# Hybrid mixer block: projection fill counts, ScalarE and VectorE order, and four-quadrant against two-quadrant small matmuls in the RWKV-7 stage

## The chip, the cores and the metric

The kernel runs on one core of one Trainium2 chip. The metric is the device time of one execution in microseconds (us), as the median of several runs.

## The reference, cut to what matters

One layer: RMSNorm and one input projection, three mixers side by side, an output projection, and a squared-ReLU MLP. All in float32, 1024 frames of 1024 features.

```python
h = rmsnorm(x, pre_mix_g)
proj = h @ w_in                      # (1024, 1024) @ (1024, 3216)
sb_in, rw_in, gla_in = split(proj)
o_sb, o_rw, o_gla = stick_breaking(sb_in), rwkv7_time_mix(rw_in), gla(gla_in)
x = x + rmsnorm(concat(o_sb, o_rw, o_gla) @ w_out)
x = x + rmsnorm(relu(rmsnorm(x) @ w_ff1) ** 2 @ w_ff2)
```

RWKV-7, six heads of 64, is the part that matters here:

```python
a, decay = sigmoid(a0 + ad @ a_up), exp(-exp(log_w))
kk = normalise(k * k_k); a_vec, b_vec = -kk, kk * a
S = S * w_t + (S @ a_t) b_t + v_t k_t        # per frame
y_t = S @ r_t                                # then group norm, bonus, gate
```

## The kernel before, in words

`front` computes the input projection and the whole RWKV-7 mixer in one block in which each engine has its own instruction stream, written out by hand. GLA, stick-breaking attention and the rest (`back`) follow; they start when `front` has ended, and the change does not touch them.

**Projection.** 52 blocks of 128 columns or fewer, 26 for each half of the frames. A block is 8 steps, and a step is three 128x128 by 128x512 matmuls (float32 as high and low parts, L1093). Ahead of each half stand 8 turning steps (L1079): TensorE transposes x, ScalarE takes the high part (`take_high`, L440), VectorE the low part (`take_low`, L688), and a turning step waits for the low part of the one two before it. In all 432 steps. For each block GpSimd makes the low part of the weights, ScalarE copies the result out of PSUM (`take_block`) and issues the load of the third block on and the store of the last, and blocks of the RWKV columns are then shifted by VectorE (`shift_block`). Both engines do it in `serve(i, label)`, which holds the engine at that place of its stream until every block that ends by that label has been taken.

**Fill.** The first 88 steps run in a row; the other 344 are the fill of the RWKV-7 stage. The table `FILL` says how many steps TensorE does at each label (`fill(i, label)`), for each of the four windows i = 0 to 3 of 256 frames; p1 to p6 are those of the preparation ahead of window 0. Since TensorE takes its instructions in order, a wait of a small matmul holds all that stands behind it.

**Preparation of a window.** TensorE `low_rank(k, "w")`, `low_rank(k, "a")` (L1122) from `low`, after `low_done(half)` has run tanh and sigmoid over that half of it (L468, L469); ScalarE `early(k)`: sigmoids and squares; TensorE `norms(k)` (L1132); VectorE `early_norms` (L768), `cumulate` (L776, L778); ScalarE `late(k)`: Ln and Exp of the norms (L520, L522), then three Exps; VectorE `keys` (L784, L787), `bvec` (L792), `amod`, `avec`, `kmod`, `btilde`, `ktilde`, `rk_product` (L796 to L818), `rtilde` (L822). Then TensorE `bonuses` (L1142) and the transposes `turn`. The preparation of window i+1 runs inside `core(i)`; only that of window 0 stands alone.

**A window** (`core(i)`): scores (L1197), then `diag` goes by DMA to another layout, VectorE inverts 16x16 blocks in 30 small instructions (`invert`, L843, L847), a DMA brings them back, and VectorE writes them into R (L948). Meanwhile TensorE does labels e, f, g1, g2, g3, `norm(i-1)` (L1170, which waits for `normed(i-1)` and `early_norms(i+1)`) and h. Then the doubling from 16 to 64 (below called the z part): six calls z32, rt16, r32, rt32, z64, r64 of 24 float32 products of 64x64 each, with fill z1 to z4 between; ScalarE copies z32, rt16, rt32, z64 out of PSUM, VectorE adds r32, r64 to R. After it come `gu`, MT/KW, Y1, the scan of four steps, and labels t1 to t3.

In the kernel before all six calls are `crossed`: the loops run over unit, row half c and then head h, and for h = 1 the product goes from row half c to the other column half, so that four neighbouring matmuls use the four 64x64 quadrants of the array and the two heads write two banks. Both heads are waited for ahead of the first matmul. `square` (L1210, used for `wv`) finishes head 0 and then head 1, with row half c always going to column half c: two quadrants in turn, and a wait for each head by itself.

Of the kernel before, what the change touches and what calls it, by code (L numbers as in the profile page):

```python
# [92 lines left out]
def front(nc, con, args, proj, mixed, levels_d):  # L93
# [8 lines left out]

    ident, col = con["ident"], con["col"]
    NG, NU, W, JC = 2, 6, 256, 4
    UN = T // W
# [15 lines left out]
    for h in range(NH):  # L121
# [5 lines left out]
    FILL = {"p1": (6,), "p2": (6,), "p3": (16,), "p4": (14,), "p5": (3,), "p6": (3,),  # L127
# [27 lines left out]
    with ExitStack() as st:  # L155
# [262 lines left out]
        def _(act):  # L418
# [97 lines left out]
            def late(k, first, then):  # L516
                b = BT[k % 2]
                first()
                act.wait_ge(s("norm_kept"), k + 1)
                act.activation(b[:], b[:], ACT.Ln).then_inc(s("ln"), 1)  # L520
                act.wait_ge(s("ln"), k + 1)
                act.activation(b[:], b[:], ACT.Exp, scale=-0.5).then_inc(s("rn"), 1)  # L522
                act.wait_ge(s("cumx"), k + 1)
                act.activation(AT[k % 2][:], AT[k % 2][:], ACT.Exp, scale=-DECAY).then_inc(s("ex"), 1)
                if k >= 2:

                    act.wait_ge(s("m_rk"), (k - 1) * NG)
                act.activation(KT[k % 2][:], RT[k % 2][:], ACT.Exp, scale=DECAY).then_inc(s("en"), 1)
                if k:
                    act.wait_ge(s("wc"), k)  # L530
                act.activation(ep[:], RT[k % 2][:], ACT.Exp, scale=-DECAY).then_inc(s("ep"), 1)
                then()
# [34 lines left out]
            def core(i):  # L567
# [12 lines left out]
                if i < LAST:  # L580
                    early(i + 1)
                    serve(i, "g1")
                    late(i + 1, lambda: root_y(i - 1) if i else None, lambda: serve(i, "g2"))
                else:
                    for label in ("e", "f", "g1"):
                        serve(i, label)
                    root_y(i - 1)
                    serve(i, "g2")
# [36 lines left out]
                if i < LAST:  # L625
                    take_turned("a", i + 1)
                    take_turned("b", i + 1)
                    serve(i, "t2")
                    take_turned("k", i + 1)
                    take_turned("v", i + 1)  # L630
                    serve(i, "t3")
                    if i == 0:
                        low_done(1)
# [12 lines left out]
            for n in range(NRW):  # L646
                take_block(n)
                if n + 2 < NRW:
                    weight_high(n + 2)
                if 2 <= n < 2 + XH:  # L650
                    square_x(XH + n - 2)
                if 3 <= n < 3 + XH:
                    root_x(XH + n - 3)
                if n == 7:
                    low_done(0)
# [17 lines left out]
        def _(dve):  # L673
# [217 lines left out]
            def core(i):  # L891
# [43 lines left out]
                if i:  # L935
                    variance(i - 1)
                invert(i)
                serve(i, "e", "f")
                if i:
                    normed(i - 1)  # L940
# [3 lines left out]
                serve(i, "g1", "g2", "g3")  # L944
# [8 lines left out]
                if nxt:  # L953
                    keys(i + 1)
                    bvec(i + 1)
# [101 lines left out]
        def _(pe):  # L1057
# [122 lines left out]
            def core(i):  # L1180
# [33 lines left out]
                def crossed(name, left, right, needs, there):  # L1214

                    n = ORDER.index(name)
                    for h in range(NG):
                        grp("t_" + ORDER[n - 2], h)
                        for need in needs:
                            grp("t_" + need, h)  # L1220
                    for u in range(NU):
                        for c in range(2):
                            for h in range(NG):
                                at, to = (c, c ^ h) if there else (c ^ h, c)
                                m = pe.matmul(bank_of(name, h)[CH[to], chunk(u)], left(h, u)[CH[at]],
                                              ident[CH[at], CH[at]] if right is None else right(h, u)[CH[at]],
                                              start=True, stop=True)
                                if u == NU - 1 and c == 1:
                                    m.then_inc(s("m_" + name), 1)

                def slot(name):
                    return lambda h, u: slots[name][:, h, u, :]
# [35 lines left out]
                crossed("z32", slot("lo32"), slot("R"), ("ld", "r16"), True)  # L1268
                fill(i, "z1")
                crossed("rt16", slot("R"), None, ("r16",), True)  # L1270
                crossed("r32", slot("s3"), slot("s0"), ("z32", "rt16"), False)
# [3 lines left out]
                crossed("rt32", slot("R"), None, ("r32",), True)  # L1275
                crossed("z64", slot("lo64"), slot("R"), ("r32",), True)
                fill(i, "z3")
                crossed("r64", slot("s3"), slot("s0"), ("z64", "rt32"), False)
# [1364 lines left out]
```

## Time and profile before

| what | us |
|---|---|
| median of 3 runs | 1683.12 (1682.62 to 1685.9) |
| the profiled execution | 1682.62 |
| its span | 1680.6 |
| TensorE (PE) busy | 1501.4 (89%) |
| VectorE (DVE) busy | 742.9 (44%) |
| ScalarE (ACT) busy | 535.4 (32%) |
| GpSimd (POOL) busy | 275.8 (16%) |

### The profile page before, as it was taken

Reading aid. Unit: us, or ns where it says so; the run is one execution under the profiler, and the core shown is the slowest. Engines: PE = TensorE matmul, PEld = TensorE weight load, DVE = VectorE, ACT = ScalarE, POOL = GpSimd, SP = SyncE. Lnnn points to the kernel's source line nnn. Section 1 sums busy time; section 2 is a strip of 40 time slices with the busy share of each in tenths; the row PEclk is TensorE's granted clock in tenths of the full one; section 3 lists DMA queues with packets and bytes.
Section 4 is the critical chain, followed back from the end, with each engine's and each line's share of the span. In section 5 each row is a group of like instructions: output and inputs, shape, how many; then the busy total and the mean of one; then the engine's idle time right before and its main releaser. Section 6 shows DMA issues by size and latency. Waiting matters only on the chain. (4 is left out here: it accounts for less than half of the span.)

```text
span 1680.6 us, 24815 instructions
## 1 busy us (share of the span) xinstructions
PE 1501.4 (89%) x10033; PEld 1158.9 (69%) x10033; DVE 742.9 (44%) x1164; ACT 535.4 (32%) x945; POOL 275.8 (16%) x288
## 2 busy tenths in 40 slices
PE   5989989897986473899898999999999999999997
PEld 4877677675764352544457878888888888888876
DVE  6356323838442681544726542424242423333336
ACT  4433312324221432667745330303121212212122
POOL 4545334122221000434510010000000000000000
PEclk9999999799997585899999999999999999999999
DMA  5545324213223003230224240111111111102014
GB/s 174 148 128 144 92 65 119 75 47 102 64 61 116 0 0 86 65 88 1 69 65 168 88 137 15 63 37 62 37 62 37 38 62 37 62 23 77 25 37 175
DMA packets 132975, 124.13 MB, mean 74 GB/s; under 512 B 19885, under 2 KB 111210, under 8 KB 132890
## 3 DMA queue, kind: packets, MB, share of 16 engines
q1 hardware_dynamic: 86384, 92.89, 17.8%
q10 hardware_dynamic: 46506, 30.04, 6.4%
q8 instruction: 61, 1.00, 0.2%
q14 instruction: 24, 0.20, 0.0%
HBM read 98.07 MB, written 24.84 MB: 73 GB/s over the span
## 5 line engine op out<-in xcount | busy, mean ns | idle before, releaser
L1788 DVE TENSOR_TENSOR bk_acc<-bk_acc,all_ps_b 128x512 f32<-128x512 f32 x128 | 88.0, 688 | 285.2 <-PE all_ps_b L1871 285.2
L1848 PE MATMUL all_ps_b<-all_hH,bk_w1L 128*128 128x512 f32 x512 | 200.2, 391 | 5.0 <-PE all_ps_b L1871 2.1
L1871 PE MATMUL all_ps_b<-bk_w2H,all_gL 128*128 128x512 f32 x512 | 200.0, 391 | 2.5 <-DVE all_gL L1778 2.5
L1871 PE MATMUL all_ps_b<-bk_w2L,all_gH 128*128 128x512 f32 x512 | 199.8, 390 | 0.0
L1871 PE MATMUL all_ps_b<-bk_w2H,all_gH 128*128 128x512 f32 x512 | 199.7, 390 | 0.0
L1848 PE MATMUL all_ps_b<-all_hH,bk_w1H 128*128 128x512 f32 x512 | 199.4, 389 | 0.0
L1848 PE MATMUL all_ps_b<-all_hL,bk_w1H 128*128 128x512 f32 x512 | 199.2, 389 | 0.0
L1093 PE MATMUL fr_ps_F<-fr_hH,fr_wL 128*128 128x512 f32 (+1 forms) x416 | 174.3, 419 | 0.0
L1093 PE MATMUL fr_ps_F<-fr_hH,fr_wH 128*128 128x512 f32 (+1 forms) x416 | 164.4, 395 | 0.8 <-issue 0.8
L1093 PE MATMUL fr_ps_F<-fr_hL,fr_wH 128*128 128x512 f32 (+1 forms) x416 | 164.5, 395 | 0.0
L1618 ACT CAST bk_w2H<-all_raw 128x1024 fp32r<-128x1024 f32 x32 | 32.8, 1047 | 354.6 <-PEq L1876 351.7
L402 POOL TENSOR_TENSOR fr_wL<-fr_raw,fr_wH 128x1024 fp32r<-128x1024 f32 (+1 forms) x52 | 125.3, 2411 | 37.0 <-ACT fr_wH L448 33.6
L1848 PEld LDWEIGHTS all_ps_b<-all_hH,bk_w1L 128*128 128x128 f32 x512 | 96.1, 188 | 28.0 <-issue 6.7
L1871 PEld LDWEIGHTS all_ps_b<-bk_w2H,all_gL 128*128 128x128 f32 x512 | 96.4, 188 | 23.0 <-DVE all_gL L1778 2.9
L1871 PEld LDWEIGHTS all_ps_b<-bk_w2L,all_gH 128*128 128x128 f32 x512 | 96.5, 189 | 20.1
L1871 PEld LDWEIGHTS all_ps_b<-bk_w2H,all_gH 128*128 128x128 f32 x512 | 96.5, 189 | 20.1
L1848 PEld LDWEIGHTS all_ps_b<-all_hH,bk_w1H 128*128 128x128 f32 x512 | 96.1, 188 | 20.2
L1848 PEld LDWEIGHTS all_ps_b<-all_hL,bk_w1H 128*128 128x128 f32 x512 | 96.1, 188 | 19.7
L1093 PEld LDWEIGHTS fr_ps_F<-fr_hH,fr_wL 128*128 128x128 f32 (+1 forms) x416 | 77.4, 186 | 24.3 <-issue 5.0
L398 POOL CAST fr_wH<-fr_raw 128x1024 fp32r<-128x1024 f32 (+1 forms) x42 | 45.6, 1086 | 285.2 <-PE fr_ps_F L1093 274.1
L1776 DVE CAST all_gH<-bk_rect 128x512 fp32r<-128x512 f32 x64 | 27.3, 427 | 147.0 <-ACT bk_rect L1670 147.0
L1093 PEld LDWEIGHTS fr_ps_F<-fr_hH,fr_wH 128*128 128x128 f32 (+1 forms) x416 | 77.6, 187 | 19.2 <-issue 0.3
(338 smaller groups left out, 2403.7 us busy)
## 6 DMA issues: line engine op xcount, KB each, us to landing
fr_raw<-in_w_in ACTq DMA_DIRECT2D x37, 512.0 KB, 4.2
bk_raw<-in_w_ff SPq DMA_DIRECT2D x32, 512.0 KB, 4.4
all_raw<-in_w_ff SPq DMA_DIRECT2D x32, 512.0 KB, 4.9
projected<-fr_stage ACTq DMA_DIRECT2D x39, 256.0 KB, 4.4
fr_raw<-in_w_in SPq DMA_DIRECT2D x13, 512.0 KB, 4.2
fr_xt<-in_x SPq DMA_DIRECT2D x8, 512.0 KB, 5.0
bk_acc<-in_x SPq DMA_DIRECT2D x8, 512.0 KB, 3.4
x_after_mixers<-bk_acc SPq DMA_DIRECT2D x8, 512.0 KB, 2.6
```

The source lines that it names most:

```text
L398: pool.tensor_copy(wH[b][:, :, 0:wd], raw[b][:, :, 0:wd]).then_inc(s(f"w_high{b}"), 1)
L402: pool.tensor_tensor(wL[b][:, :, 0:wd], raw[b][:, :, 0:wd], wH[b][:, :, 0:wd].bitcast(F32), ALU.subtract).then_inc(s(f"w_low{b}"), 1)
L1093: m = pe.matmul(F[b][0:wd, :], w[b][:, k, 0:wd], a[:, k, :], start=(k == 0 and q == 0), stop=(k == KB - 1 and q == 2))
L1618: act.copy(w2H[:, i, :], raw2[i % 2][:]).then_inc(w2_high, 1)
L1776: dve.tensor_copy(gH[:, i, hs], g32).then_inc(g_high, 1)
L1788: dve.tensor_tensor(acc[:, j, ds], acc[:, j, ds], ybank[g % 4][:], ALU.add).then_inc(collected, 1)
L1848: m = pe.matmul(bank[s][h][:], w[s][:, k, :], a[:, k, hs], start=(k == 0 and q == 0), stop=(k == KB - 1 and q == 2))
L1871: m = pe.matmul(ybank[g % 4][:], a[:, i, ts], w[:, i, ds], start=(i == 0 and q == 0), stop=(i == FB - 1 and q == 2))
```

## The change

It does five things, all in `front`:

1. Other counts in `FILL`. Steps ahead of window 0: 48 become 29. Window 0's g1, g2, g3: 16, 16, 16 become 40, 40, 20, and most of its later labels shrink; window 0 still ends with step 304. In windows 1 and 2 g2 and g3 are 4 and 5 for 2 and 3, and t1 is 4 for 3. In window 3 g1 to g3 are 4, 4, 5 for 6, 6, 6, t1 is 4 for 3 and t2 is 2 for 7.
2. `low_done(0)` runs after the last of the first ten blocks instead of within their loop; `low_done(1)` runs ahead of `early(2)` in window 1 instead of at the end of window 0.
3. In `late`, Ln and Exp of the norms come ahead of `first()`, which is `serve(0, "p3")` for window 0 and `root_y` later.
4. On VectorE `variance` moves behind `invert`; `normed`, `keys` and `bvec` move between g1 and g2, ahead of the write of R (L948).
5. The six calls of the z part become `square` or `turned`, which has the loops of `square` with the identity as moving operand.

```diff
-    FILL = {"p1": (6,), "p2": (6,), "p3": (16,), "p4": (14,), "p5": (3,), "p6": (3,),
-            "a": (5, 2, 2, 2), "b": (4, 1, 1, 1), "c": (4, 1, 1, 1), "d": (4, 1, 1, 1),
-            "e": (6, 2, 2, 2), "f": (6, 2, 2, 2), "g1": (16, 4, 4, 6), "g2": (16, 2, 2, 6), "g3": (16, 3, 3, 6),
+    FILL = {"p1": (2,), "p2": (3,), "p3": (6,), "p4": (12,), "p5": (3,), "p6": (3,),
+            "a": (6, 2, 2, 2), "b": (4, 1, 1, 1), "c": (4, 1, 1, 1), "d": (4, 1, 1, 1),
+            "e": (8, 2, 2, 2), "f": (8, 2, 2, 2), "g1": (40, 4, 4, 4), "g2": (40, 4, 4, 4), "g3": (20, 5, 5, 5),
             "h": (3, 1, 1, 1), "z1": (2, 1, 1, 1), "z2": (2, 1, 1, 1), "z3": (2, 1, 1, 1), "z4": (2, 1, 1, 1),
-            "u": (10, 2, 2, 2), "m": (10, 2, 2, 2), "n": (8, 1, 1, 1),
-            "s0": (4, 1, 1, 1), "s1": (4, 1, 1, 1), "s2": (4, 1, 1, 1),
-            "t1": (20, 3, 3, 3), "t2": (12, 2, 2, 7), "t3": (8, 2, 2, 99)}
+            "u": (4, 2, 2, 2), "m": (4, 2, 2, 2), "n": (3, 1, 1, 1),
+            "s0": (2, 1, 1, 1), "s1": (2, 1, 1, 1), "s2": (2, 1, 1, 1),
+            "t1": (10, 4, 4, 4), "t2": (8, 2, 2, 2), "t3": (7, 2, 2, 99)}
...
             def late(k, first, then):
                 b = BT[k % 2]
-                first()
                 act.wait_ge(s("norm_kept"), k + 1)
                 act.activation(b[:], b[:], ACT.Ln).then_inc(s("ln"), 1)
                 act.wait_ge(s("ln"), k + 1)
                 act.activation(b[:], b[:], ACT.Exp, scale=-0.5).then_inc(s("rn"), 1)
+                first()
...
                 if i < LAST:
+                    if i + 1 == UN // 2:
+                        low_done(1)
                     early(i + 1)
...
-                    if i == 0:
-                        low_done(1)
...
-                if n == 7:
-                    low_done(0)
+            low_done(0)
             early(0)
...
-                if i:
-                    variance(i - 1)
                 invert(i)
                 serve(i, "e", "f")
                 if i:
-                    normed(i - 1)
+                    variance(i - 1)
                 if nxt:
                     early_norms(i + 1)
                     cumulate(i + 1)
-                serve(i, "g1", "g2", "g3")
+                serve(i, "g1")
+                if i:
+                    normed(i - 1)
+                if nxt:
+                    keys(i + 1)
+                    bvec(i + 1)
+                serve(i, "g2", "g3")
                 dve.wait_ge(s("back_in"), i * 16 + 16)
...
-                if nxt:
-                    keys(i + 1)
-                    bvec(i + 1)
                 serve(i, "h", "z1")
...
+                def turned(name, before):
+                    n = ORDER.index(name)
+                    for h in range(NG):
+                        grp("t_" + ORDER[n - 2], h)
+                        grp("t_" + before, h)
+                        for u in range(NU):
+                            for c in range(2):
+                                m = pe.matmul(bank_of(name, h)[CH[c], chunk(u)], slots["R"][CH[c], h, u, :],
+                                              ident[CH[c], CH[c]], start=True, stop=True)
+                        m.then_inc(s("m_" + name), 1)
...
-                crossed("z32", slot("lo32"), slot("R"), ("ld", "r16"), True)
+                square("z32", slot("lo32"), slot("R"), ("ld", "r16"))
                 fill(i, "z1")
-                crossed("rt16", slot("R"), None, ("r16",), True)
-                crossed("r32", slot("s3"), slot("s0"), ("z32", "rt16"), False)
+                turned("rt16", "r16")
+                square("r32", slot("s3"), slot("s0"), ("z32", "rt16"))
...
-                crossed("rt32", slot("R"), None, ("r32",), True)
-                crossed("z64", slot("lo64"), slot("R"), ("r32",), True)
+                turned("rt32", "r32")
+                square("z64", slot("lo64"), slot("R"), ("r32",))
                 fill(i, "z3")
-                crossed("r64", slot("s3"), slot("s0"), ("z64", "rt32"), False)
+                square("r64", slot("s3"), slot("s0"), ("z64", "rt32"))
```

## Rows read from the trace of the kernel before

**Rows 1.** Windows of `front` by stage: busy us (instructions) of each engine, PEclk

```profile
77.70:118.60 40.90, 36.34 (x150) 28.52 (x150) 23.70 (x16) 12.30 (x21) 23.71 (x12) 0.96 0.51 149
...
191.90:208.40 16.50, 12.43 (x369) 10.75 (x368) 11.75 (x17) 10.21 (x20) 3.40 (x2) 1.00 0.19 51
208.40:287.10 78.70, 72.94 (x676) 59.26 (x677) 18.59 (x34) 12.16 (x24) 30.80 (x18) 0.98 0.30 85
287.10:369.20 82.10, 71.20 (x1191) 55.51 (x1191) 50.15 (x92) 29.10 (x57) 17.68 (x10) 0.88 0.27 74
369.20:446.90 77.70, 66.70 (x1199) 51.74 (x1197) 49.32 (x89) 27.21 (x56) 19.41 (x10) 0.98 0.29 78
446.90:530.40 83.50, 72.64 (x1213) 54.19 (x1210) 40.17 (x81) 17.96 (x42) 14.58 (x10) 0.95 0.19 52
```

**Rows 2.** Waits of PE, 77 to 531 us: total, times, longest

```profile
PE fr_ps_K L1225 <- DVE fr_R L948: 13.7, 3, 5.8
PE fr_ps_K L1225 <- ACT fr_s L571: 5.7, 7, 1.4
PE fr_ps_S L1142 <- DVE fr_sa L818: 4.6, 1, 4.6
PE fr_ps_S L1351 <- DVE fr_state L886: 4.3, 1, 4.3
PE fr_ps_S L1170 <- DVE fr_bt L768: 3.8, 2, 2.1
...
PE fr_ps_F L1079 <- DVE fr_hL L688: 1.8, 1, 1.8
PE fr_ps_S L1176 <- ACT fr_out L564: 1.6, 1, 1.6
...
PE fr_ps_S L1170 <- DVE fr_Y L870: 0.8, 1, 0.8
```

**Rows 3.** Windows view of L1093 alone, amid the densest fill of window 0

```profile
166.00:186.00 20.00, 20.00 (x90) 1.00 0.49 135
```

**Rows 4.** Timeline of window 1 at `wv` and `low_rank(2, "w")`: start, us, instruction

```profile
299.39 1.61 PE L1210 MATMUL fr_ps_K<-fr_nat_v,fr_ak 64*64 64x64 f32 x48
...
300.45 0.94 DVE L862 TENSOR_REDUCE fr_small<-fr_s 128x12 f32<-128x768 f32 x1
...
300.93 1.56 PE L1122 MATMUL fr_ps_S<-fr_low,fr_ups 32*128 32x256 f32 x6
301.05 0.48 ACT L579 COPY fr_aw<-fr_ps_K 128x384 f32<-128x384 f32 x1 [0.22 <-PE fr_ps_K L1210]
```

**Rows 5.** Timeline of window 2, z part

```profile
409.73 0.93 PE L1225 MATMUL fr_ps_K<-fr_s 64*64 64x64 f32 x48 [1.11 <-ACT fr_s L571]
410.70 1.02 DVE L914 TENSOR_TENSOR fr_R<-fr_R,fr_ps_K 128x384 f32<-128x384 f32 x2 [1.68 <-PE fr_ps_K L1225]
```

**Rows 6.** Timeline of ACT at `low_done(0)`, and at the tenth block

```profile
68.65 1.28 ACT L468 ACT_TABLE_LOAD   x1
...
71.88 0.63 ACT L469 ACTIVATE fr_low<-fr_low 64x512 f32<-64x512 f32 x1
```
```profile
77.75 0.69 ACT L463 ACTIVATE fr_stage<-fr_ps_F,fr_rest 128x512 f32<-128x512 f32 x1 [4.53 <-PE fr_ps_F L1093]
```

**Rows 7.** Timeline of DVE in the preparation of window 0

```profile
101.81 1.58 DVE L787 TENSOR_TENSOR fr_kk<-fr_kk,fr_bt 128x768 f32<-128x768 f32 x1 [2.63 <-ACT fr_bt L522]
103.43 0.96 DVE L792 TENSOR_TENSOR fr_bt<-fr_kk,fr_sa 128x768 f32<-128x768 f32 x1
...
114.69 0.95 DVE L818 TENSOR_TENSOR fr_sa<-fr_rs,fr_sw 128x768 f32<-128x768 f32 x1
```

**Rows 8.** Timeline of two turning steps in window 0's z part

```profile
192.84 1.09 PE L1079 MATMUL fr_ps_F<-all_ident,fr_xt 128*128 128x128 f32 x8
...
193.89 1.28 ACT L440 ACTIVATE fr_hH<-fr_ps_F,all_col 128x512 fp32r<-128x512 f32 x2
194.63 1.41 DVE L688 SCALAR_TENSOR_TENSOR fr_hL<-fr_ps_F,all_col,fr_hH 128x512 fp32r<-128x512 f32 x2 [23.82 <-ACT fr_hH L440]
```

**Rows 9.** Timeline of DVE in window 2, from the end of `invert` to R

```profile
396.84 0.95 DVE L870 TENSOR_TENSOR fr_Y<-fr_Y,fr_small 128x768 f32<-128x768 f32 x1
...
403.40 1.03 DVE L948 TENSOR_TENSOR fr_R<-fr_back,fr_packed 128x384 f32<-128x384 f32 x2
```

**Rows 10.** Windows view of the longest stretch of `front` at half clock

```profile
321.50:337.10 15.60, 14.18 (x254) 11.08 (x255) 9.05 (x12) 6.11 (x14) 0.00 (x0) 0.50 0.25 77
```

**Rows 11.** Timeline of DVE at the end of window 3

```profile
522.92 0.96 DVE L870 TENSOR_TENSOR fr_Y<-fr_Y,fr_small 128x768 f32<-128x768 f32 x1 [0.53 <-ACT fr_small L556]
```

More of the change, by code:

```diff
@@ L1212, in square, with slot @@
                         m.then_inc(s("m_" + name), 1)
-                def crossed(name, left, right, needs, there):
+                def slot(name):
+                    return lambda h, u: slots[name][:, h, u, :]
+                def turned(name, before):
                     n = ORDER.index(name)
@@ L1218, in crossed @@
                         grp("t_" + ORDER[n - 2], h)
[L1219 to L1232, printed above, removed]
+                        grp("t_" + before, h)
[4 more added lines that the diff above has]
+                        m.then_inc(s("m_" + name), 1)
                 x = i % 2
```

## The prediction

> **What bounds the kernel now.** I read the page first (PE is busy 89% of the span), then the windows view cut at the stages of `front`, then PE's waits, then the timeline around each wait. In `front` PE is the bound and it takes its stream in order. From 77.7 us to the end of window 3 it is idle 4.6 us in the preparation, 4.1 in window 0's z part, 5.8 in the rest of window 0, and 10.9, 11.0 and 10.9 in windows 1, 2, 3 (stretch minus busy) [rows 1]. No other engine is busy for more than 71% of any of these stretches. So the end of `front` is start + PE's work + PE's idle time + what half clock costs. The 432 projection steps are the same before and after: moving them costs nothing and gains nothing but through the idle time that they cover or open. I therefore sum idle time and added work, not lengths of windows. What follows `front` starts at its end and shifts as a whole.
>
> A step costs 0.68 us: 90 matmuls in 20 us, less the two under way at the edges, three a step [rows 3].
>
> **1. The z part, square for crossed.** `wv` is a `square` of the same 24 products of 64x64 and takes 1.61 us for its 48 records [rows 4]; a `crossed` call at full clock takes 0.93 [rows 5]. So each call costs 0.68 us more, 24 calls 16.3 us. Against it stands that each head is handed on by itself. The waits inside the z part that this can close are 5.7 us for ScalarE's copies and 1.8 for the low part in a turning step [rows 2], and 0.8 for VectorE's adds: the rest of window 0's 4.1 (z part) [rows 1]. A square's head 0 is ready after 0.8 us and copied 0.5 us later [rows 4], before head 1 is done at 1.6, so r32 no longer waits. I keep 0.6 us, as block 29 now ends with window 0's z1 and ScalarE must take it before its copies. Sum: 16.3 - 8.3 + 0.6 = +8.6. The ends are 0 (next paragraph) and +12.
>
> The Trainium skill, in "TensorEngine Tiling (Array Packing)", section PSUM Bottleneck, says that tiling speeds up the matmuls but not the evacuation of PSUM, which may become the bottleneck. By it the slower matmuls would hide behind the copies. The trace has such waits, but they are the 8.3 us above and not the 16.3; going wholly by the page the term would be 0.
>
> **2. `low_done(0)` ahead of `low_rank(0, "w")`.** It is two table loads and two activations, from 68.65 to 72.51, 3.86 us [rows 6], and lies today under the projection. After the change it starts when block 9 has been taken, at 78.44 [rows 6], and ends at 82.3. PE comes to `low_rank` at 77.7 and has everything behind it held: +4.7 us (82.35 + a semaphore, minus 77.65).
>
> The Trainium skill, in "ScalarE: Activation LUTs", section What ACT_TABLE_LOAD costs, puts a switch of tables at about 2.66 us with its drain. By that, as an estimate, `low_done` would be 2.8 us longer and this term 7.5. The row shows 1.28 for the load and the next activation straight behind, so the row's figure stays.
>
> **3. The gap ahead of `bonuses(0)`.** Today PE waits 4.6 us for `rk_product` [rows 2], which ends at 115.64; VectorE had waited 2.63 us for Ln and Exp, which stand behind the fill of p3 [rows 7]. After: `low_rank` w 82.4 to 83.9, sigmoids 1.2, `low_rank` a to 86.8, three steps of fill, `norms` done near 90.1, half a us earlier than now. Ln no longer waits, so L787 starts near 98.6 instead of 101.8. From there to the end of `rk_product` is 13.8 us today [rows 7], eight instructions of one size, of which L792 takes 0.96 and L787 1.58: some are stretched while GpSimd works. Without any stretching it is 8 x 0.96 = 7.7. PE feeds GpSimd less now; I take 11.9: bonuses at 110.5, bounds 109 and 112.4. But p3 and p4 hold 18 steps for 30, so PE runs dry at 90.1 + 12.2 = 102.3. Idle 8.2 for 4.6: +3.6 (bounds 2.1 to 5.5).
>
> **4. The turning steps.** 216 steps stand ahead of the eight turns. Before they fall on z1 to z4, two at a time; now in g2 in a row, each waiting for the low part of the one two before. One round is turn 0.55, high 0.64, low 0.70 and semaphores 0.15, so about 2.05 us for two [rows 8]; the first block after them waits for the seventh low part. That is 8.2 us for 8 x 0.55 of work; with ScalarE still at block 25 when the first turn ends: +4.3 idle (bounds 2 and 5). Their old wait was counted in 1.
>
> **5. Window 0's scan.** The wait of 4.3 for L886 [rows 2] comes from a block that ends with s0, so VectorE shifts it and does `rk_product` before the second scan step. With the new counts no block ends in s0 to s2; block 31 ends a step before n does. About 0.5 stays: -3.9 (bounds -4.3 and 0).
>
> **6. R and the fill ahead of it.** Today PE waits for `norm` 1.7 + 2.1 + 0.8 and for L948 3.65 + 4.2 + 5.8 in windows 1 to 3 [rows 2], 18.3 in all.
> - Window 1: `low_done(1)` starts behind the last copy of `wv`, at 301.54 [rows 4], and takes 3.86; `low_rank(2, "w")` stood at 300.93. Idle +4.5, and all of `early(2)` and `norms(2)` behind it is late by as much. But the inversion runs on, and with 13 g steps for 9 PE gets to z32 near 324.8, when R is just ready, for 321.5 now. The old 5.4 of idle go: -0.9.
> - Window 2: `invert` ends at 396.9 and R is written at 403.4, 6.5 later [rows 9]. VectorE now has `variance` (0.94 + 0.17), norms, scan, difference, `normed`, L784, L787, L792 in between: 2.9 us more of queue before R. R moves out by 1.6 to 3 us, four more steps are 2.7. -0.4.
> - Window 3: R comes by DMA and not by VectorE's queue, so nothing moves it, but five fewer g steps stand ahead (3.4 us), and five fewer in t1 and t2 before the last `norm`, which PE now reaches as `normed` (522.92 + 0.96 [rows 11]) ends; only one instead of two is left at the very end. +5.2 of idle in all.
> Sum +3.9, bounds -1 and +7.
>
> **7. Clock.** The longest half-clock stretch costs 14.18/2 = 7.1 us of work [rows 10] and begins in the wait for R of window 1, which item 6 fills. I take it as gone with 7 in 10: -5. The gap of item 5 lies in a stretch with a mean clock of 0.98, which is 0.02 x 78.7 = 1.6 us of loss [rows 1]: -1.6. Two new gaps over 4 us come in (+1.6 each) and wider ones in window 3 (+0.5). Rounded -2.8, bounds -8 and +6.
>
> **Sum.** 8.6 + 4.7 + 3.6 + 4.3 - 3.9 + 3.9 - 2.8 = +18.4 us. The profiled execution took 1682.6 with a span of 1680.6, so 1701.0; the median lies 0.5 above it, 1701.5. I give 1701. This kernel's runs tell about 0.2% (3.4 us) from no change.
>
> **Rivals.**
> - *The z part is bound by the copies out of PSUM*, item 1 is 0: 1692.5. For it: 5.7 us of waits for copies. Against: rt32 and z64 run without any wait, and gate and fill stand between the others.
> - *Half clock stays*: the stretch of window 1 does not go, or another comes: 1701 + 5 to 7 = 1707. For it: the new gap of 4.5 us stands 15 us ahead of the old one.
> - *Nothing on balance*: the 9.7 us of items 2 and 3 (4.7, 3.6 and the clock) and those of 4 turn out to be covered by the shorter chain, and item 1 is 0: 1683. Against: PE is in order, and the waits named stand in its stream.
> - *The waits for R close, faster*: if VectorE gets R out earlier since `variance` leaves the front of `invert`, and the added fill covers the rest, the 18.3 us of waits go, with them the 7.1 of item 7 and window 2's 0.02 x 77.7 = 1.6 [rows 1], -27 in place of about +1 for items 6 and 7: near 1673. It decides if more than about 17 of these 27 are won. Against: the queue ahead of R grows by 2.9 us, window 2 and 3 wait for the DMA in `invert` anyway, and window 3 has less fill.
>
> **How the numbers follow.** Forecast (all items within bounds) 0.6; copies bind 0.12; half clock stays 0.14; nothing on balance 0.06; waits for R close 0.08. Faster by over 0.2%: 0.08. Within 0.2%: 0.06. Slower by over 0.2%: 0.86. The range takes in the copies and clock cases with their own spread of some 4 us: 1688 to 1712, leaving out the last two.
>
> **What would show it.** L1225 near 1.6 us a call at full clock and PE busy 16 us longer there. A PE wait of 4 to 5 us at L1122 behind L469, twice. A wait at L1142 of some 8. Gaps at L1079 in a row, in the middle of window 0. No wait over 1 us at L1351. L948 in window 2 some 9 us behind the end of `invert`. In window 3 a wait of 6 us for L1170. I am wrong if L1225 stays under 1 us a call, if the wait for L948 goes in all windows, or if the clock is full through windows 1 to 3.

## The result and the profile after

The kernel after the change takes 1714.72 us (median of 4 runs, 1712.32 to 1715.6), the kernel before, run beside it, 1684.51 (4 runs). The ratio is 1.0177, with an interval of 1.016 to 1.0195: slower by 30 us. In a second set, beside the experiments, it was 1708.74 (6 runs) against 1683.26 (13 runs), 1.0148 (1.0121 to 1.0175), slower by 25.5. The forecast had the sign right and the size too small: 1714.7 lies outside 1688 to 1712.

The profiled execution of after took 1707.6 us, span 1705.7. That is 25.1 above before's span of 1680.6, so the profiles show 25 of the 30 us. `front` carries them: from 77.7 us to its last matmul it is 452.7 us long before and 477.3 after, +24.6. What follows `front` changes by less than 1 us in all.

Two rows of the windows view show the whole of `front`, first in before and then in after. Columns are as in [rows 1].

```profile
77.70:530.40 452.70, 405.05 (x5369) 316.15 (x5368) 225.50 (x386) 129.08 (x253) 143.24 (x82) 0.96 0.31 86
```
```profile
77.70:555.00 477.30, 429.65 (x5368) 336.39 (x5368) 223.09 (x386) 135.08 (x256) 142.85 (x82) 0.94 0.30 82
```

The gap between stretch and PE's busy time is the idle time: 452.70 - 405.05 = 47.6 before and 477.30 - 429.65 = 47.7 after. So PE waits no longer than it did, and all 24.6 us lie in its busy time. But busy time is of two kinds: the same matmuls take nearly twice as long at half clock (the six of `low_rank(0, "w")` take 2.92 us there and 1.56 at full clock, in rows shown further down). The next view tells them apart. These windows of after were laid around the stretches in which PE was granted half its clock; their second number is PE's busy time.

```profile
81.90:88.80 6.90, 6.70 (x15) 4.48 (x16) 0.00 (x0) 2.53 (x7) 0.00 (x0) 0.51 0.89 274
109.20:116.10 6.90, 4.78 (x16) 3.85 (x17) 3.93 (x7) 0.96 (x2) 0.00 (x0) 0.51 0.00 0
208.20:215.10 6.90, 5.99 (x18) 4.63 (x18) 1.93 (x3) 1.38 (x2) 0.00 (x0) 0.51 0.00 0
317.50:331.10 13.60, 13.60 (x29) 8.83 (x29) 5.25 (x14) 5.47 (x11) 3.29 (x2) 0.50 0.24 55
419.90:426.70 6.80, 3.69 (x25) 2.90 (x27) 6.73 (x7) 2.26 (x4) 1.65 (x1) 0.50 0.42 116
481.30:484.70 3.40, 3.40 (x63) 2.54 (x56) 2.71 (x7) 0.05 (x1) 0.00 (x0) 0.50 0.86 233
501.80:508.60 6.80, 5.40 (x63) 4.08 (x63) 1.03 (x2) 0.96 (x2) 0.00 (x0) 0.50 0.07 16
549.60:555.00 5.40, 4.28 (x9) 2.10 (x9) 1.98 (x3) 1.07 (x3) 0.00 (x0) 0.50 0.00 0
```

Their busy times add up to 47.8 us. At full clock that work would take about half, so half clock costs 23.9. This is an estimate: with the 2.92 to 1.56 above it would be 22.3. Summed by halves too, before loses 16.7, of which the stretch of [rows 10] is 7.1. This gives three parts, which the rest of this text uses for every kernel:

| `front`, us | length | idle | lost at half clock | work at full clock |
|---|---|---|---|---|
| before | 452.7 | 47.6 | 16.7 | 388.3 |
| after | 477.3 | 47.7 | 23.9 | 405.8 |
| difference | +24.6 | 0 | +7.2 | +17.5 |
| forecast | +18.4 | +4.9 | -2.8 | +16.3 |

The forecast's row takes work from item 1 (16.3), the clock from item 7, and everything else as idle time (-8.3 + 0.6 + 4.7 + 3.6 + 4.3 - 3.9 + 3.9).

The same table by stage needs the windows of after that answer to [rows 1]: the preparation, window 0 up to its z part, the z part, the rest of window 0, and windows 1 to 3.

```profile
77.70:122.00 44.30, 34.26 (x137) 26.20 (x137) 20.31 (x19) 18.28 (x31) 16.02 (x8) 0.85 0.34 101
122.00:233.60 111.60, 107.15 (x726) 83.48 (x725) 40.54 (x68) 25.93 (x42) 54.18 (x32) 0.97 0.44 119
233.60:250.40 16.80, 15.64 (x314) 13.06 (x314) 9.48 (x12) 4.52 (x9) 3.39 (x2) 1.00 0.18 49
250.40:299.20 48.80, 47.91 (x607) 39.22 (x606) 14.14 (x26) 10.84 (x23) 17.09 (x10) 1.00 0.30 82
299.20:388.00 88.80, 78.84 (x1216) 61.55 (x1215) 50.35 (x92) 30.84 (x59) 21.83 (x12) 0.92 0.27 74
388.00:472.10 84.10, 74.55 (x1212) 58.99 (x1211) 47.27 (x89) 27.72 (x55) 18.78 (x11) 0.96 0.27 76
472.10:555.00 82.90, 71.29 (x1175) 53.89 (x1174) 41.00 (x81) 16.94 (x37) 11.56 (x8) 0.91 0.16 41
```

Stretch minus busy gives idle times of 10.0, 4.5, 1.2, 0.9, 10.0, 9.6 and 11.6 us. The lengths must not be compared with those of [rows 1] one by one, since the projection steps have moved from the outer stages into window 0; the idle times can. Last, the waits of PE, which answer to [rows 2] (total, times, longest):

```profile
PE fr_ps_S L1169 <- DVE fr_Y L868: 10.6, 3, 5.1
PE fr_ps_S L1121 <- ACT fr_low L468: 9.1, 2, 4.6
PE fr_ps_S L1141 <- DVE fr_sa L816: 5.6, 1, 5.6
PE fr_ps_K L1196 <- DVE fr_rb L903: 4.3, 3, 2.1
...
PE fr_ps_K L1209 <- DVE fr_R L950: 2.6, 3, 1.4
...
PE fr_ps_K L1209 <- ACT fr_s L570: 0.8, 2, 0.7
```

Three things are to be seen. The wait for R, L948 before and L950 after, was 13.7 us and is now 2.6. The waits for ScalarE's copies in the z part, 5.7 before, are 0.8. In their place stand 9.1 us for `low_done`, and 10.6 for `norm`, which waits for `normed` on VectorE's queue (4.6 before, [rows 2]). The idle time has been exchanged, not added to.

### The profile page after: what moved, and what is told of

It reads as the page before. It is cut to its first block and busy times, and to the rows that moved or that the text cites. A ratio compares the mean times of both kernels' runs of the same rounds, so it can differ in the third digit from the quotient of the medians.

```text
span 1705.7 us, 24803 instructions
## 1 busy us (share of the span) xinstructions
PE 1526.6 (90%) x10033; PEld 1179.7 (69%) x10033; DVE 740.4 (43%) x1164; ACT 537.9 (32%) x945; POOL 275.3 (16%) x288
```

## The experiments

Each kernel is before or after with one part changed, timed in turn with the kernel before. They ran in three sets on three chips. The medians of before in the three are 1682.28, 1682.92 and 1683.26, so medians of different sets may be compared to about 1 us, beyond their own spread. The profiled execution is what the three parts are made from, so its numbers stand beside the medians.

### The z part alone

```
# before, with the three kinds of crossed products as in after
-                crossed("z32", slot("lo32"), slot("R"), ("ld", "r16"), True)
+                square("z32", slot("lo32"), slot("R"), ("ld", "r16"))
...
-                crossed("rt16", slot("R"), None, ("r16",), True)
...
+                turned("rt16", "r16")
...
```

> The kernel before with the six calls of the z part as square or turned, and nothing else changed. Theory A (work, idle time and half clock add up on the tensor engine): work in the z parts up by 16 to 17 us, 7 us of the waits inside them gone, half clock about as before: 7 to 11 us slower. Theory B (the z part is bound by the copies out of PSUM): 0 to 2 us.

1686.38 us (12 runs) against 1682.28 (17 runs), 1.0026 (1.0014 to 1.0038): +4.1 us. Whole `front` of this kernel:

```profile
77.70:537.70 460.00, 417.79 (x5368) 330.10 (x5368) 225.29 (x386) 130.74 (x253) 144.68 (x82) 0.97 0.30 85
```

Idle is 42.2 and the loss at half clock 12.3, so the work is 405.5: +17.2 over before, for 16.3 forecast. Idle fell by 5.4 in all, and within the four z parts from 8.3 to 1.6. So both figures of item 1 hold, 16 us of work and 7 back from waits. The loss at half clock fell by 4.4 too, which was not forecast. That is not this one execution alone: the granted clock over a whole run has the median 0.9525 in the 12 runs of this kernel and 0.948 in the 17 beside them. The sum is +7.3 for `front` in the profile. The median says +4.1, which is below the 7 to 11 expected and above the 0 to 2 of theory B; the profiled run was the slowest of the 12 (1692.95).

The Trainium skill, in "TensorEngine Tiling (Array Packing)", section PSUM Bottleneck, says that the copy out of PSUM may become the bottleneck once tiling has made the matmuls faster. By that the slower matmuls would hide behind the copies, and the trace does not agree: with +17.2 us of work and 5.4 us less idle time, the work did not hide; only the waits did.

The reverse, after with `crossed` in the z part:

> The changed kernel with the six calls crossed again. Theory A: about 10 us faster than the changed kernel, so some 20 us slower than before, with 17 us less work in the z parts and 5 to 7 us more waits. Theory B: no more than 2 us faster than the changed kernel.

1700.31 us (6 runs), 1.012 (1.01 to 1.014), 8.4 under after_again (the changed kernel timed once more, see below), though the intervals of the two ratios overlap. Its `front` is 468.1 with work 388.9, so 16.9 of work is gone; idle is 51.6 (+3.9) and the loss at half clock 27.6 (+3.7). The slower products cost about 4 to 8 us, from both sides.

### The move of `low_done` alone

```
# before, with low_done as in after
                 if i < LAST:
+                    if i + 1 == UN // 2:
+                        low_done(1)
                     early(i + 1)
...
-                    if i == 0:
-                        low_done(1)
...
-                if n == 7:
-                    low_done(0)
+            low_done(0)
             early(0)
```

> The kernel before with low_done moved to stand ahead of the first and of the third low_rank. Theory A: a wait of 4.6 us at the first and of 4.5 at the other; the second is taken from the later wait for R, and the first is followed by half clock of some 2 to 3 us: 5 to 9 us slower. Rival C (the preparation's later wait for bonuses takes it in): 0 to 2 us.

1692.02 us (6 runs), 1.0062 (1.0047 to 1.0076): +9.7 us, just above the 5 to 9 of theory A. `front` is 10.3 longer, of which idle is 2.0 and half clock 8.4. The two stretches behind the new waits:

```profile
82.30:92.50 10.20, 10.20 (x26) 7.42 (x27) 0.00 (x0) 2.39 (x6) 0.00 (x0) 0.59 0.64 206
311.20:328.30 17.10, 13.16 (x27) 8.64 (x28) 8.92 (x33) 9.73 (x18) 2.72 (x2) 0.54 0.33 92
```

In the first PE does not wait at all and still runs at a mean 0.59 of its clock. By the three parts most of this move's cost stands under half clock. But the parts trade with each other: a PE that is slowed comes later to its next wait and waits less there. What the clock alone costs is told by the kernel after next.

The reverse, after with `low_done` where it was:

> The changed kernel with low_done back in its old two places. Theory A: 5 to 10 us faster than the changed kernel (the 4.6 us wait at 77.5 us and the half clock of 82 to 89 and of 317 to 331 us go). Rival C: under 2 us faster.

1695.97 us (6 runs), 1.0083 (1.0067 to 1.0098), 12.8 under after_again and more than the 5 to 10 expected. `front` is 467.4, 9.9 shorter than in after. Idle is 47.1, as in after; the loss at half clock is 13.0 for 23.9, and the granted clock of whole runs has the median 0.951 for 0.944 in after_again. Where after had its long stretch, this kernel is at full clock, though PE is idle there for 4.9 us in all:

```profile
306.90:331.40 24.50, 19.57 (x125) 14.74 (x125) 22.91 (x46) 11.10 (x21) 6.91 (x4) 1.00 0.41 112
```

### The same waits, with PE kept busy

If the clock and not the wait is what costs, it should help to keep PE at work in the wait without letting it get on any sooner. Nothing reads the result of the added matmuls.

```
# after
+            def warm(bank, n):
+                for _ in range(n):
+                    pe.matmul(bank[:], hH[:, 0, 0:P], hH[:, 1, :], start=True, stop=True)
...
                 if n == "w":
-                    pe.wait_ge(s("low_done"), 1 if k < UN // 2 else 2)
...
+                    if k in (0, 2):
+                        warm(S[0], 19 if k == 0 else 19)
+                    pe.wait_ge(s("low_done"), 1 if k < UN // 2 else 2)
```

> The changed kernel, with 19 matmuls of 128x512 whose result nobody reads (4.3 us) put into each of the two waits for low_done. Theory A (the wait costs its length and then a stretch at half clock): the two stretches behind them, 3 and 7 us of loss, go; the tensor engine reaches the same places as early or earlier, 7 to 11 us faster than the changed kernel, so near 1704. Theory D (the half clock has nothing to do with these waits and would come anyway): as the changed kernel.

1704.8 us (1701.77 to 1707.57, 5 runs), 1.0127 (1.0099 to 1.0155). First, two rows of after's timeline (start, us, instruction, wait), then the same place in this kernel, whose source is six lines longer:

```profile
82.10 2.92 PE L1121 MATMUL fr_ps_S<-fr_low,fr_ups 32*128 32x256 f32 x6 [4.64 <-ACT fr_low L468]
317.40 2.90 PE L1121 MATMUL fr_ps_S<-fr_low,fr_ups 32*128 32x256 f32 x6 [4.45 <-ACT fr_low L468]
```
```profile
77.59 4.47 PE L1109 MATMUL fr_ps_S<-fr_hH 128*128 128x512 f32 x19
82.41 1.56 PE L1127 MATMUL fr_ps_S<-fr_low,fr_ups 32*128 32x256 f32 x6 [0.35 <-ACT fr_low L468]
310.11 4.60 PE L1109 MATMUL fr_ps_S<-fr_hH 128*128 128x512 f32 x19
314.64 1.56 PE L1127 MATMUL fr_ps_S<-fr_low,fr_ups 32*128 32x256 f32 x6
```

`low_rank(0, "w")` starts at 82.41 instead of 82.10, and the one at 314.64 stands 4.5 us behind the start of its wait, as in after, so nothing is released earlier. Yet they take 1.56 us instead of 2.92 and 2.90, and the stretches at 82 and 317 are gone. That these stretches follow from PE standing still in the wait is shown.

What they cost is less than their length says. The loss at half clock is 15.7 for 23.9, 8.2 less, but `front` is only 3.4 us shorter. The added matmuls are 9.4 us of work where 9.1 us of waiting stood, and idle fell by no more than 4.7: PE comes sooner to its later waits and waits longer there. Taking the two waits away altogether made `front` 9.9 us shorter. So of what the move of `low_done` costs, about a third (3.4 of 9.9, from one profile each) is the clock behind the waits, and the rest the waits themselves. The medians tell the same, 4 and 12.8 us under after_again, but the intervals of the ratios, 1.0099 to 1.0155 here and 1.0121 to 1.0175 for after_again, overlap, so the first figure is not settled by them.

### The order of VectorE and ScalarE alone

```
# before, the order of late() and of VectorE's calls in window i as in after
-                first()
                 act.wait_ge(s("norm_kept"), k + 1)
...
+                first()
                 act.wait_ge(s("cumx"), k + 1)
...
-                if i:
-                    variance(i - 1)
                 invert(i)
...
```

> The kernel before with the new order of the vector and scalar engines only (Ln and Exp first, variance behind the inversion, normed, keys and bvec ahead of R). Theory A: the chain to bonuses is 3 us shorter and its wait goes from 4.6 to about 1.5, but R comes 2 to 3 us later in window 2 and 1 to 2 in window 1: -1 to +3 us. Theory F (the order gives the inversion a head start): 3 to 6 us faster.

1687.22 us (12 runs), 1.0017 (0.9999 to 1.0035): not told from no change, though its median is 4.3 us up and `front` 5.6 in the profile, of which idle is 4.9. The wait ahead of `bonuses(0)` went from 4.6 only to 4.3 us, where 1.5 was expected. VectorE no longer waits for Ln, but its instructions grew. Its timeline, then GpSimd's:

```profile
101.15 3.04 DVE L792 TENSOR_TENSOR fr_bt<-fr_kk,fr_sa 128x768 f32<-128x768 f32 x1
...
112.35 3.09 DVE L818 TENSOR_TENSOR fr_sa<-fr_rs,fr_sw 128x768 f32<-128x768 f32 x1
```
```profile
100.39 2.99 POOL L402 TENSOR_TENSOR fr_wL<-fr_raw,fr_wH 128x1024 fp32r<-128x1024 f32 x1
...
111.69 2.93 POOL L402 TENSOR_TENSOR fr_wL<-fr_raw,fr_wH 128x1024 fp32r<-128x1024 f32 x1
```

L792 took 0.96 in before [rows 7]. Here it starts 0.76 us into a GpSimd subtraction that ends at 103.38, and ends 0.81 us behind it: it looks as if it stood until GpSimd was done and then took about its usual time. L818 does the same. The Trainium skill, in "SBUF — State Buffer", section Who interferes with whom, says that a VectorE instruction with two SBUF inputs contends with a GpSimd instruction that reads SBUF, for a port that is held exclusively. By that rule, the trace agrees: 3.04 and 3.09 in place of 0.95. So a chain of such instructions started earlier also meets other subtractions, and what it gains is a matter of how the two line up. In windows 1 and 2 the new order costs waits at `norm` of 5.8 and 6.7 us (1.7 and 2.1 before), for waits for R that fall from 3.7 and 4.2 us to 1.1 each. So the order by itself moves R's wait to `norm` and adds to it.

### The counts alone, and taken back

```
# before, with the whole of after's FILL; the line of window 0's g labels
-            "e": (6, 2, 2, 2), "f": (6, 2, 2, 2), "g1": (16, 4, 4, 6), "g2": (16, 2, 2, 6), "g3": (16, 3, 3, 6),
...
+            "e": (8, 2, 2, 2), "f": (8, 2, 2, 2), "g1": (40, 4, 4, 4), "g2": (40, 4, 4, 4), "g3": (20, 5, 5, 5),
...
```

> The kernel before with the new fill counts only. Theory A: turning steps in a row +4, the first wait for bonuses longer by 8 or more since the chain to it is as long as before and 19 steps fewer lie ahead, window 3 +5, scan of window 0 and waits for R of windows 1 and 2 some 9 to 12 less; half clock as it falls: 4 to 12 us slower. Theory E (the counts are better fitted to the waits): 3 to 8 us faster.

1692.04 us (1682.24 to 1695.14, 8 runs), 1.005 (1.0028 to 1.0073): +9 us. Its profiled execution was its fastest, 1682.24, in which `front` is 2.3 us longer than before's. So the profile does not show where the others lose time. Their granted clock hints at it: it is 0.950 and 0.952 in the two fastest runs (1682.2 and 1684.2) and 0.940 to 0.947 in the six others (1689.7 to 1695.1).

> The changed kernel with the old fill counts. Theory A (the parts add up): as much faster than the changed kernel as fill_only was slower than before, 7 to 11 us, so near 1706. Theory G (the counts suit the rest of the change): no faster than the changed kernel, or slower.

After with the old counts: 1702.25 us (6 runs), 1.01 (1.0074 to 1.0127), 6.5 under after_again, where 7 to 11 was expected; the intervals of the two ratios just overlap. From both sides the counts cost 6 to 9 us. In the profile of this kernel `front` is 473.2: work 404.5, idle 48.5, half clock 20.2.

### After once more

> The changed kernel once more, beside the others of this set. Theory A: 28 to 32 us slower than before, of which 17 us are work in the z part and the rest half clock; idle time in the front part within 2 us of before.

1708.74 us (1705.49 to 1715.16, 6 runs), 1.0148: +25.5 us, less than the 28 to 32 expected. In its profile the work in `front` is 405.7, idle 51.2 (3.6 above before, where I had said within 2) and the loss at half clock 19.8. So two executions of one kernel agree in their work to 0.1 us, while one loses 4 us more at half clock and waits 3.5 us less, and `front` is 477.3 in one and 476.7 in the other. Again the two trade: their sum (71.6 and 71.0) is firmer than either. The wait of 4.45 us for `low_done` in window 1 is there in both, but only 6.8 us at half clock follow it here, for 13.6 in after:

```profile
316.90:323.60 6.70, 6.43 (x14) 4.27 (x15) 5.62 (x15) 2.61 (x7) 0.00 (x0) 0.50 0.04 6
```

The Trainium skill, in "TensorE: Matmul & The Clock Gate", section Part 1: The HAM clock gate, says of the first matmuls of a kernel that the number which runs at the lower clock varies from run to run. The trace shows the same far behind the start, with these 13.6 and 6.8 us.

### Filler against before's own waits

```
# before, with warm() as above
             def bonuses(k):
+                if k == 0:
+                    pe.wait_ge(s("norm_kept"), 1)
+                    warm(S[0], 16)
...
                 if i:
+                    grp("t_ld", 0)
+                    warm(K[0], (0, 6, 8, 2)[i])
                     norm(i - 1)
                 fill(i, "h")
+                if i:
+                    warm(K[0], (0, 12, 14, 20)[i])
```

> The kernel before, with such unread matmuls in its waits for bonuses (16), for norm (6, 8, 2 in windows 1 to 3) and for R (12, 14, 20). Theory A: half clock in the front part falls from 17 us of loss to some 5, with no more time waited: 8 to 12 us faster than before. Theory D: no change, or slower by what the unread matmuls run past the end of a wait (under 2 us).

1680.93 us (12 runs), 0.9987 (0.9971 to 1.0002). The loss at half clock fell from 16.7 to 9.0 and `front` from 452.7 to 449.5 in the profile, but the median by only 2 us, within what can't be told from no change. The hope of 8 to 12 us missed: the added matmuls are 18.5 us of work for 13.9 us less idle time, so they outlast some waits, and PE shows two new stops of 4.6 us in all (3.1 the longest) that nothing in the profile releases.

### Counts chosen for the scan only

The one gain of the change's counts, item 5, needs few of them:

```
# before
-            "u": (10, 2, 2, 2), "m": (10, 2, 2, 2), "n": (8, 1, 1, 1),
-            "s0": (4, 1, 1, 1), "s1": (4, 1, 1, 1), "s2": (4, 1, 1, 1),
-            "t1": (20, 3, 3, 3), "t2": (12, 2, 2, 7), "t3": (8, 2, 2, 99)}
+            "u": (10, 2, 2, 2), "m": (10, 2, 2, 2), "n": (13, 1, 1, 1),
+            "s0": (2, 1, 1, 1), "s1": (2, 1, 1, 1), "s2": (2, 1, 1, 1),
+            "t1": (21, 3, 3, 3), "t2": (12, 2, 2, 5), "t3": (10, 2, 2, 99)}
```

> The kernel before with counts that let no projection block end in s0 to s2 of window 0 (n 13, s0 to s2 2 each, t1 21) nor on its last step (t3 10; window 3's t2 5). Theory A: the waits of 4.3 us for the scan and of 2.4 us in window 1's scores go, and the two stretches at half clock behind them: 6 to 10 us faster than before. Rival H (the waits come back at the next block's end): within 3 us.

1675.94 us (1670.92 to 1679.66, 8 runs), 0.9951 (0.9927 to 0.9974): faster by 7.3 us. The wait of 4.3 us in the scan [rows 2] is down to 0.3, while that in window 1's scores did not go (2.4 us became 1.1 and 1.2); idle is 42.4 for 47.6 and work the same (389.0).

> The same with the unread matmuls of warm_before (10, 12, 16 ahead of R). Theory A: half clock in the front part down to under 6 us of loss, 10 to 15 us faster than before and 2 to 6 faster than counts alone. Rival D: as counts.

With filler matmuls added (16 ahead of `bonuses(0)`, and (0, 6, 8, 2) and (0, 10, 12, 16) at the two places in the windows): 1671.98 us (6 runs), 0.9923 (0.9897 to 0.9948). This is the best kernel of the study, 11.3 us under before. Its `front`:

```profile
77.70:522.00 444.30, 414.21 (x5438) 324.81 (x5436) 225.97 (x386) 128.69 (x253) 142.93 (x82) 0.98 0.31 88
```

Idle is 30.1 and the loss at half clock 8.5, for 16.7 before and under 6 expected. The intervals of the last two kernels overlap, so the filler's own share is not settled.

## Why the forecast was right in its sign and short in its size

The kernels side by side, for `front` in us of the profiled execution, and the median of the granted clock over all timed runs:

| kernel | `front` | idle | half clock | work | clock |
|---|---|---|---|---|---|
| before | 452.7 | 47.6 | 16.7 | 388.3 | 0.948 to 0.949 |
| z part | 460.0 | 42.2 | 12.3 | 405.5 | 0.9525 |
| `low_done` | 462.9 | 49.7 | 25.1 | 388.2 | 0.9465 |
| order | 458.3 | 52.5 | 17.1 | 388.6 | 0.948 |
| counts of the change | 455.0 | 46.5 | 18.7 | 389.8 | 0.9445 |
| after, first | 477.3 | 47.7 | 23.9 | 405.8 | 0.942 |
| after_again | 476.7 | 51.2 | 19.8 | 405.7 | 0.944 |
| after, `low_done` back | 467.4 | 47.1 | 13.0 | 407.3 | 0.951 |
| after, PE busy in the waits | 473.9 | 43.0 | 15.7 | 415.2 | 0.948 |

The four parts by themselves cost 0.26, 0.62, 0.17 and 0.50%, together 1.55% or 26 us; the whole costs 1.48 to 1.77% in its two sets. In the profiles they lengthen `front` by 7.3, 10.3, 5.6 and 2.3 us, together 25.5, for 24.6 of the whole. So they add up, and no interplay is needed to explain the total. The step of the forecast that failed is item 7, the clock.

**Item 1, the z part (+8.6): held.** Work +17.5 for 16.3, and waits inside the z parts 1.8 for 8.3. A call is 1.6 us at full clock, as forecast; window 2 of after:

```profile
434.20 1.61 PE L1224 MATMUL fr_ps_K<-all_ident,fr_R 64*64 64x64 f32 x48
435.65 1.57 PE L1209 MATMUL fr_ps_K<-fr_R,fr_lo 64*64 64x64 f32 x48
```

**Item 2, `low_done` (+4.7): the wait held to the tenth.** It is 4.64 us in the row at 82.10 above. Its price did not: see item 7.

**Item 3, ahead of `bonuses(0)` (+3.6): too high, by the mechanism of item 7.** VectorE came nearly as forecast, with L818's equal ending at 111.3 for 110.5. That is partly luck: the chain from L787's equal on began 2.4 us later than forecast (100.99 for 98.6) and took 10.3 us for 11.9. But PE was at half clock from 81.9 to 88.8 and ran dry at 105.7 instead of 102.3. So the wait was 5.6 us and not 8.2, and the preparation's idle time 10.0 for the 12.9 that follow from [rows 1] and items 2 and 3. The missing 2.9 are paid as half clock.

**Item 4, the turning steps (+4.3): held.** Window 0 up to its z part has 4.5 us idle. Two of the five gaps:

```profile
203.58 1.32 PE L1078 MATMUL fr_ps_F<-all_ident,fr_xt 128*128 128x128 f32 x8 [1.36 <-DVE fr_hL L686]
205.80 1.32 PE L1078 MATMUL fr_ps_F<-all_ident,fr_xt 128*128 128x128 f32 x8 [0.90 <-DVE fr_hL L686]
```

With the others (0.23, 0.90, 0.91) they make 4.3. What I did not foresee is that the clock falls at 208.2, while they last, and stays down until 215.1: another 3.0 us, though no gap is over 1.4 us.

**Item 5, the scan (-3.9): held.** The wait is 0.34 for 4.26, and the kernel with only these counts is faster by 7.3 us.

**Item 6, R and the fill (+3.9): right in window 1, smaller in window 3.** Window 1 waits 4.45 us at `low_rank(2, "w")` for 4.5 forecast. Windows 1 and 2 are idle for 10.0 and 9.6 us. From [rows 1], less some 1.4 each of z waits and with the item's terms, 8.6 and 9.2 were due. In window 2 the queue and the wait are not as I had them. `invert` ends at 413.2 and R is written 11.9 us behind it, for some 9 forecast, as `normed` met a subtraction of GpSimd:

```profile
419.26 3.10 DVE L868 TENSOR_TENSOR fr_Y<-fr_Y,fr_small 128x768 f32<-128x768 f32 x1
...
425.14 1.02 DVE L950 TENSOR_TENSOR fr_R<-fr_back,fr_packed 128x384 f32<-128x384 f32 x2
```

PE's main wait comes before R, at `norm`, 5.1 us; for R it waits another 0.6. That window 2 still comes to 9.6 is luck. Window 3 was to be 14.7 and is 11.6: the last `norm` waits 2.7 us and not the 6 that I wanted to see.

**Item 7, the clock (-2.8): this is the step that failed.** I took window 1's long stretch as gone, because item 6 fills the wait that it begins in. The fill is there and the wait is gone. But the stretch begins now at 317.5, at the end of the new wait of 4.45 us, and PE's 13.6 us of uninterrupted work lie in it: 6.8 us of loss for the old 7.1. I had priced the two new gaps over 4 us at 1.6 each. That was what such gaps did in before: three waits of 4.57, 4.26 and 4.16 us there stand with 3.4 us at half clock each. It left out the wait of 3.65 us for R in window 1, which had the 15.6 us of [rows 10] behind it.

```profile
115.20:118.60 3.40, 2.91 (x7) 2.27 (x8) 1.30 (x2) 0.00 (x0) 0.00 (x0) 0.50 0.00 0
244.90:248.30 3.40, 3.32 (x28) 2.85 (x29) 1.25 (x3) 0.00 (x0) 0.00 (x0) 0.50 0.02 5
405.30:408.70 3.40, 3.32 (x66) 2.27 (x56) 3.34 (x4) 1.61 (x4) 0.00 (x0) 0.50 0.73 213
```

In after the gap at 82 cost 3.4, the one in window 1 6.8, the turning steps 3.0. Measured, the item is +7.2 in the profiled execution, outside even its bound of +6; in the repeat it is +3.1 (19.8 - 16.7). The 10.0 us between -2.8 and +7.2, less 4.9 of idle time that did not come and with 1.2 of work more, make 6.3, for the 6.2 by which the profiled `front` passes the forecast. Since idle time and half clock trade, their sum is the fairer test: forecast +2.1 (4.9 - 2.8), measured +7.2 and, in the repeat, +6.6. That the idle time came out under the forecast is thus in part the price of the slower clock and no success of items 3 and 6.

Three runs bear this out. With `low_done` alone the half clock costs 8.4 more. With it alone taken back the long stretch of window 1 is gone, as item 7 had it, and the loss 10.9 less than in after at the same idle time (6.8 less than in the repeat, at 4.1 less idle). And with PE busy in the same waits the stretches go, although PE is released no earlier; but that gives back 3.4 us of `front`, not the whole of the 8.2. The column of the granted clock, which has all runs in it and not one profile each, goes the same way.

**The rivals.** "Half clock stays" had the right mechanism, at 14% and with 5 to 7 us, which is near the 6 us of the profile. That it lands at 1707, the time of the profiled execution (1707.6), is partly luck: the remainder was not right term by term, and the median is 7 us above. "Copies bind" was wrong in its cause, as the work came in full. "Waits for R close" came true in its first half, 13.7 us going to 2.6, but they returned as waits for `low_done` and `normed`. The sum of "nothing on balance" has a slip: 1701 less 8.6, 9.7 and 4.3 is 1678 and not 1683.

**What stays open.** The median of the first set is 7 us above its profiled execution, and I have no profile of such a run. The granted clock was 0.944 in the profiled run and 0.941 to 0.943 in the four others. As (1 - clock) x span this is 95.5 us in the one and 97.7 to 101.1 in the others, so 2 to 6 us of the 5 to 8 can be half clock; the rest is not explained. Nor is it shown what decides how long PE stays at half clock after a gap: 3.4 us behind three waits of 4.2 to 4.6 us in before, 6.9 behind the wait at 82 in after, and 13.6 or 6.8 behind that at 317, in two executions of one kernel.

## What to carry to other kernels

Split the time of a stage bound by TensorE into idle, work at full clock and loss at half clock, and forecast each. The work came out within 1.2 us here. Idle time and half clock trade with each other, so check a forecast by their sum too. A wait of 4 to 5 us put into PE's stream was followed here by 3 to 15 us at half clock (the longest behind the second wait of the kernel with `low_done` alone); before counting an old half-clock stretch as gone, look for the next wait ahead of it. But do not book the whole loss as time: keeping the clock up in two such waits took away 8.2 us of loss and made the stage 3.4 us shorter. Of a change with several parts, take the one that gains and time it alone: here a change that was slower by 25 to 30 us held an effect worth 7.

## What was not expected of the hardware

- Gaps that are short one by one can be followed by half clock too. Four gaps of 0.23 to 1.36 us between 201.3 and 208.0 in after were followed by 6.9 us at half clock, and by 10.2 in the repeat. Not every such row is: in before four gaps of 0.19 to 1.78 us between 194.8 and 204.4 left the clock full.
- The same wait in the same kernel was followed by 13.6 us at half clock in one execution and 6.8 in another; in the first PE was busy all through.
- Matmuls whose result is not read, put into a wait of PE, took the two stretches at half clock away: 19 of them in 4.5 us. PE was released 0.3 us later in one of the waits and no later in the other.
- Instructions of VectorE that began while GpSimd was in a subtraction ended 0.8 us behind the end of that subtraction. They took up to 3.2 us for their usual 0.95, with the order of before and of after alike. In after, GpSimd's row first:

```profile
102.93 2.98 POOL L401 TENSOR_TENSOR fr_wL<-fr_raw,fr_wH 128x1024 fp32r<-128x1024 f32 x1
```
```profile
100.99 0.96 DVE L785 TENSOR_TENSOR fr_kk<-fr_kk,fr_bt 128x768 f32<-128x768 f32 x1
...
103.58 3.15 DVE L794 SCALAR_TENSOR_TENSOR fr_sw<-fr_sa,all_col 128x768 f32<-128x768 f32 x1
...
110.31 0.95 DVE L816 TENSOR_TENSOR fr_sa<-fr_rs,fr_sw 128x768 f32<-128x768 f32 x1
```

  L785 and L816 stand clear of GpSimd's subtractions and take 0.95. L794 begins 0.65 us into one that ends at 105.91 and ends at 106.73. In before, L787 [rows 7] ends at 103.39, behind a subtraction that ends at 102.57.
